# Conditioning weights read in blocks of 128 rows by 2048 columns in place of blocks of 1024 rows by 256 columns

## The edit

Each `w_ada` is now three groups of 2048 columns, and a group is eight chunks of 128 rows by all 2048 columns, one transfer of 1 MB each. For a chunk PE does four matmuls of 32 x 512 (`row_sums`), one for each column group of the array; they add up in one bank over the eight chunks. After the eighth there is one copy of the whole bank to `line` (128 x 512), four turns (`row_turns`) and one bias (`side_bias`). A stage with two groups uses the same bank for both: ahead of the second group's first sums PE waits for `rows_biased`, which VectorE counts after the first one's bias.

The sides are dealt out anew. Conv has group 1 of the first layer (8 chunks), attention group 2 and group 0 of the first latent layer (16); `group_norm`, `rms_modulate` and `route` have none, and `keep_warm` matmuls stand there in their place. In latent layer 0 the window stage has group 1 of its own layer and group 0 of the next (16), the query stage group 2 (8); in layer 1 each has one (8 and 8). The two expert pieces that `route` loaded are loaded in `rms_modulate` (`late_pieces`).

```diff
-MODS = 6 * D // CW
-FRONT1, FRONT2 = 8, 8
-ENDS, SPLIT1 = 13, 17
-SIDES2 = 3, 6
-SIDES1 = {"conv": (8, 12), "attention": (12, 24)}
+MODW = KC * CW
...
-        "fold": (i[:, None] % 32 == np.arange(2)[None, :]).astype(f),
-        "pick": (i[:, None] == 32 * np.arange(4)[None, :]).astype(f),
+        "pick": (i[:, None] == (32 * np.arange(4)[:, None] + np.arange(2)[None, :]).reshape(1, 8)).astype(f),
...
+        def add_rows(a, group):
+            for k in range(KC):
+                plan.append([((slice(0, 1), slice(0, MODW)), a[:, k:k + 1, MODW * group:MODW * group + MODW])])
+                shape.append((1, MODW))
...
+        add_rows(rows(d["w_ada"][0]), 1)
+        add_rows(rows(d["w_ada"][0]), 2)
+        add_rows(rows(d["w_ada_2"][0]), 0)
...
+            add_rows(rows(d["w_ada_2"][l]), 1)
+            if l + 1 < LAYERS:
+                add_rows(rows(d["w_ada_2"][l + 1]), 0)
+            add_rows(rows(d["w_ada_2"][l]), 2)
...
+    def plan_rows(self, groups, bank):
...
+        chunks = [(group, k) for group in groups for k in range(KC)]
...
+        self.next_use += len(chunks)
+        return dict(first=first, chunks=chunks, bank=self.bank[bank], pieces=len(chunks) + 3 * len(groups))
...
+    def row_sums(self, pe, side, x):
...
+        (_, nv, _), k = side["chunks"][x]
+        n, cond, bank = side["first"] + x, self.cond if nv == 1 else self.cond_pair, side["bank"]
+        w, landed = self.slot(n)
+        if k == 0 and x > 0:
+            pe.wait_ge(self.rows_biased.sem, self.rows_biased.at(x // KC))
+        pe.wait_ge(self.landed[n % SLOTS], landed)
+        for g in range(4):
+            mm = self.nc.tensor.matmul(bank[32 * g:32 * g + 32, :], cond[:, k, :], w[:, 0, 512 * g:512 * g + 512],
+                                       start=(k == 0), stop=(k == KC - 1), skip_group_check=True)
...
+    def row_turns(self, pe, side, x):
...
+        out = side["bank"][:, 0:16 * nv].rearrange("p (g j v) -> p j g v", j=4, v=nv)
+        pe.wait_ge(self.rows_taken.sem, self.rows_taken.at(x // KC + 1))
+        for j in range(4):
...
+        mm.then_inc(self.rows_turned.sem, self.rows_turned.one())
...
+        copy(self.line[:, :], side["bank"]).then_inc(self.rows_taken.sem, self.rows_taken.one())
...
+        for x, (_, k) in enumerate(side["chunks"]):
+            self.row_sums(pe, side, x)
             yield
-        self.side_last(pe, side)
-        yield
+            if k == KC - 1:
+                yield
+                self.row_turns(pe, side, x)
+                yield
...
-            if step % 4 == 2:
-                self.side_copy(dve, self.nc.vector.tensor_copy, side, step // 4)
+        for x, (_, k) in enumerate(side["chunks"]):
             yield
-        self.side_bias(dve, side)
-        yield
+            if k == KC - 1:
+                self.side_copy(dve, self.nc.vector.tensor_copy, side, x)
+                yield
+                yield
+                self.side_bias(dve, side, x)
+                yield
 
     def out_project(self, width, vectors, scaled, sums=False, ahead=None):
...
-                for step in range(8):
-                    self.side_step(pe, side, step)
+                for x in range(4):
+                    self.row_sums(pe, side, x)
...
-                for step in range(8, 4 * side["chunks"]):
-                    self.side_step(pe, side, step)
-                self.side_last(pe, side)
+                for x in range(4, KC):
+                    self.row_sums(pe, side, x)
...
+                self.keep_warm(self.bank[6], 6, 512)
...
-                for step in range(4):
-                    self.side_step(pe, side, step)
+                self.keep_warm(self.bank[4], 2, 512)
...
-                self.keep_warm(self.bank[4], 2, 512)
-                for step in range(4, 4 * side["chunks"]):
-                    self.side_step(pe, side, step)
-                self.side_last(pe, side)
...
+    def late_pieces(self, sp):
+
+        for j in range(SHARED, SHARED + RINGED):
+            counter, value = self.free_at[self.n_moe - SLOTS + 2 * (j - SHARED) + 1]
+            sp.wait_ge(counter.sem, value)
+            self.moe_load(sp, j, j % 2)
+        self.moe_load(sp, EARLY[3], EARLY[3] % 2)
...
-            for step in range(4):
-                self.side_step(pe, side, step)
-            self.keep_warm(self.bank[7], 1, 512)
+            self.keep_warm(self.bank[7], 2, 512)
             pe.wait_ge(self.xhi_ready.sem, self.xhi_ready.at(4))
             first_bias(0)
-            for step in range(4, 8):
-                self.side_step(pe, side, step)
...
+        side = self.plan_rows([(f"b_ada{l}", 2, 1)] + [(f"b_ada{l + 1}", 2, 0)] * (l + 1 < LAYERS), 7)
...
+        side = self.plan_rows([(f"b_ada{l}", 2, 2)], 7)
```

More of the change, by code:

```diff
@@ L457, in plan_sides @@
-    def plan_sides(self, parts):
-        first, count = self.next_use, 0
-        for bias, x0, x1 in parts:
-            for x in range(x0, x1):
-                count += 1
-                self.done_at.append(0)
-                self.free_at.append((self.rows_summed, self.rows_summed.count + count))
-        self.next_use += count
-        return dict(first=first, columns=[x for _, x0, x1 in parts for x in range(x0, x1)], chunks=count, biases=parts,
-                    nv=2, sums=self.bank[7][:, 0:CW], turned=self.bank[7][:, CW:CW + 4 * MODS])
@@ L489, in side_step @@
-    def side_step(self, pe, side, step):
-        x, quarter = step // 4, step % 4
-        nv, n = side["nv"], side["first"] + x
-        w, landed = self.slot(n)
-        cond = self.cond if nv == 1 else self.cond_pair
-        if quarter == 0:
-            if x > 0:
-                pe.wait_ge(self.rows_taken.sem, self.rows_taken.at(x))
-                self.side_turn(side, x - 1)
-            pe.wait_ge(self.landed[n % SLOTS], landed)
-        if quarter < 2:
-            mm = self.row_sums(side["sums"], cond, w, range(4 * quarter, 4 * quarter + 4))
-        if quarter == 1:
-            mm.then_inc(self.rows_summed.sem, self.rows_summed.one())
@@ new lines, in side_bias @@
+    def side_bias(self, dve, side, x):
+        (bias, nv, group), _ = side["chunks"][x]
+        dve.wait_ge(self.rows_turned.sem, self.rows_turned.at(x // KC + 1))
+        self.nc.vector.tensor_tensor(
+            self.mod[:, 2 * group:2 * group + 2, :, 0:nv].rearrange("p i c v -> p (i c) v"),
+            side["bank"][:, 0:16 * nv].rearrange("p (i v) -> p i v", v=nv),
+            self.vec(bias)[:, 16 * group:16 * group + 16].unsqueeze(2).to_broadcast([P, 16, nv]), ALU.add)\
+            .then_inc(self.rows_biased.sem, self.rows_biased.one())
@@ L694, in rms_modulate, with _ @@
         rstd = self.stat[:, 0, 0:S]
-        side = self.plan_side(SIDES2, "b_ada0", 2) if ahead else None
         with self.stage() as block:
-            if side:
-                @block.sync
-                def _(sp):
-                    ahead(sp)
-                    self.refill(sp, side["chunks"])
+            @block.sync
+            def _(sp):
+                ahead(sp)
             @block.vector
@@ L1502, in _ @@
             def _(sp):
-                self.refill(sp, side["chunks"])
+                self.refill(sp, len(side["chunks"]))
             @block.tensor
@@ L1545, in _ @@
                     .then_inc(self.act_ready.sem, self.act_ready.one())
-                for x in range(0, side["chunks"]):
-                    self.side_copy(act, nc.scalar.copy, side, x)
+                self.side_copy(act, nc.scalar.copy, side, KC - 1)
             @block.vector
@@ L1649, in _ @@
                         .then_inc(self.act_ready.sem, self.act_ready.one())
-                for x in range(1, side["chunks"]):
-                    self.side_copy(act, nc.scalar.copy, side, x)
     def experts(self):
@@ L1923, in scalar @@
                     e.then_inc(self.act_ready.sem, self.act_ready.one())
-            for x in range(side["chunks"]):
-                self.side_copy(act, nc.scalar.copy, side, x)
         return dict(b2_loaded=self.n_loaded + 16, sync=sync, tensor=tensor, ranked=ranked, item_tables=item_tables, vector=vector, scalar=scalar)
```

121 lines of the change are left out of this document (25 added, 96 removed).

## The program it belongs to

```
def hybrid_layer(x, c, ..., w_ada, b_ada, ...):
    mod = (jax.nn.silu(c) @ w_ada + b_ada).reshape(b, N_MOD, 1, d)
    shift1, scale1, gate1, shift2, scale2, gate2 = (mod[:, i] for i in range(N_MOD))
    h = rms_norm(x, norm1_g) * (1 + scale1) + shift1
...
def second_block(x, c, ctx, c_ctx, w_ada, b_ada, ...):
    for l in range(DEPTH_2):
        mod = (silu_c @ w_ada[l] + b_ada[l])[:, None, :]
        mod_c = silu_cc @ w_ada[l] + b_ada[l]
        sh1, sc1, g1, sh2, sc2, g2 = jnp.split(mod, 6, axis=-1)
        sh1c, sc1c, g1c, sh2c, sc2c, g2c = jnp.split(mod_c, 6, axis=-1)
```

## The kernel as it stood

| | us |
|---|---|
| median of three runs | 2445.2 (2442.72 to 2449.12) |
| the profiled execution | 2442.0 |
| its span in the trace | 2440.2 |
| PE busy | 2296.3 (94%) |
| VectorE busy | 954.5 (39%) |
| ScalarE busy | 640.9 (26%) |
| GpSimd busy | 114.0 (5%) |

### One profiled run, no edit

The page is one execution under the profiler, slowest core; times in us unless marked ns, Lnnn a source line. Parts: engine busy times, 40 slices in busy tenths (PEclk is TensorE's granted clock), DMA queues, the critical chain, the costliest instruction groups (busy, mean ns, idle before and its releaser), DMA issues. The chain is left out here.

```text
span 2440.2 us, 34018 instructions
## 1 busy us (share of the span) xinstructions
PE 2296.3 (94%) x13940; PEld 1484.1 (61%) x13940; DVE 954.5 (39%) x1759; ACT 640.9 (26%) x1028; POOL 114.0 (5%) x133
## 2 busy tenths in 40 slices
PE   7998999999999999999999998999999999889998
PEld 4867444333444434444478555678888877558997
DVE  3455322211111111111233666654344454657654
ACT  3343111100000001000142444342121253444433
POOL 0200000000000000000000023200000100111001
PEclk9999999999999999999999999999999999989999
DMA  9667799999999999999823533232332324535652
GB/s 339 160 222 266 276 406 428 428 429 428 427 429 428 428 429 429 428 428 429 331 95 126 173 127 116 69 104 66 116 104 78 104 84 137 162 116 139 189 169 91
DMA packets 257003, 606.01 MB, mean 248 GB/s; under 512 B 9696, under 2 KB 219616, under 8 KB 231296
## 3 DMA queue, kind: packets, MB, share of 16 engines
q1 hardware_dynamic: 256896, 604.48, 65.4%
HBM read 603.40 MB, written 1.05 MB: 248 GB/s over the span
## 5 line engine op out<-in xcount | busy, mean ns | idle before, releaser
L2020 PE MATMUL banks<-moe_ring,moe_x 128*64 128x512 f32 (+1 forms) x1920 | 352.7, 611 | 42.0 <-DMA moe_ring<-in_w_mlp 42.0
L2020 PEld LDWEIGHTS banks<-moe_ring,moe_x 128*64 128x64 f32 (+1 forms) x1920 | 116.9, 129 | 266.3 <-issue 265.6
L2232 DVE SCALAR_TENSOR_TENSOR res<-banks,mod,res 128x256 f32<-128x256 f32 x136 | 59.5, 479 | 519.2 <-PE banks L2041 501.3
L2586 PE MATMUL banks<-ff_xhi,ff_whi 128*128 128x512 f32 (+1 forms) x704 | 238.7, 339 | 7.1 <-DVE ff_xlo L2482 6.4
L2586 PE MATMUL banks<-ff_xhi,ff_wlo 128*128 128x512 f32 (+1 forms) x704 | 237.7, 338 | 0.0
L2586 PE MATMUL banks<-ff_xlo,ff_whi 128*128 128x512 f32 (+1 forms) x704 | 237.5, 337 | 0.0
L568 DVE TENSOR_TENSOR ff_wlo<-ring,ff_whi 128x2048 fp32r<-128x2048 f32 (+2 forms) x72 | 152.0, 2112 | 97.4 <-ACT ff_whi L559 94.9
L2125 ACT COPY moe_x<-banks 128x256 f32<-128x256 f32 x68 | 25.4, 373 | 596.8 <-PE banks L1980 596.8
L559 ACT CAST ff_whi<-ring 128x2048 fp32r<-128x2048 f32 (+2 forms) x72 | 126.8, 1761 | 124.8 <-PE banks L2618 118.3
L2586 PEld LDWEIGHTS banks<-ff_xhi,ff_whi 128*128 128x128 f32 x704 | 134.3, 191 | 23.9 <-DVE ff_xlo L2482 6.2
L2586 PEld LDWEIGHTS banks<-ff_xhi,ff_wlo 128*128 128x128 f32 x704 | 134.3, 191 | 14.0
(11 more groups left out here) (444 smaller groups left out, 3551.5 us busy)
## 6 DMA issues: line engine op xcount, KB each, us to landing
moe_ring<-in_w_mlp SPq DMA_DIRECT2D x128, 2048.0 KB, 17.1
ring<-in_w_mlp SPq DMA_DIRECT2D x64, 2048.0 KB, 15.7
ring<-in_w_ada SPq DMA_DIRECT2D x128, 512.0 KB, 4.6
ring<-in_w_ffn_in SPq DMA_DIRECT2D x88, 512.0 KB, 5.1
ring<-in_w_in SPq DMA_DIRECT2D x60, 512.0 KB, 4.7
ring<-in_w_out SPq DMA_DIRECT2D x24, 512.0 KB, 4.3
ring<-in_w_ffn_out SPq DMA_DIRECT2D x32, 384.0 KB, 3.2
front<-in_w_ada SPq DMA_DIRECT2D x8, 1024.0 KB, 15.3
```

The source lines that it names most:

```text
L2020: mm = nc.tensor.matmul(u_bank[o][c:c + n_cols, :], x[:, 2 * kk + r, c:c + n_cols], self.moe_piece(2 * kk + m)[:, at:at + 512], start=Fals ...
L2232: return nc.vector.scalar_tensor_tensor(r, source, self.mod[:, 5, d, 0:1], r, ALU.mult, ALU.add)
L2586: mm = nc.tensor.matmul(bank[:, 0:width], w[:, k, :], xp[:, k, :], start=(k == 0 and term == 0), stop=(k == KC - 1 and term == 2))
```

## Timing with the edit

Change in run time: -0.62%.

The changed kernel takes 2431.04 us (median of six runs, 2427.1 to 2434.92); the kernel before, in six runs beside it, 2446.1. The ratio is 0.9938, 95% interval 0.9923 to 0.9952: 15 us faster. The forecast was 2429.4. A second set of runs, beside twenty of the kernel before, gave 0.9959 (0.9945 to 0.9973), 10 us; so 10 to 15.

What follows compares the result with a forecast made beforehand. PE was taken to be nearest to full in the joint latent stages; first layer +2.3, latent layers -20.1, clock +2 gave -15.8, so 2442.0 became 2426.2, plus 3.2 for the median 2429.4. Eight in ten: 2418 to 2444.

Steps and rivals of the forecast that it cites:

- the 2 added back for the clock: Four joint latent stages: PE waits more, so one more 3.4 us half-clock stretch; 2 us added to the sum.
- One of the prediction's own signs of being wrong: Wrong if query stages keep their length, PE waits for attention's row blocks, or transposes and attention start at half clock.
- The expert layer passes shifts on: Expert layer: its end is its stream's start (280.47) plus a fixed time, so earlier shifts pass one for one.
- The price of a block: Conditioning: a row block's sums 1.06 us, a group's turns 1.05; eight blocks 9.5 us instead of 14.7.
- Conv, +6: Conv stage: four late row blocks load 2.5 us apart, so it ends 5.0 to 6.8 us later; 6 taken.
- rival (b): First layer's loads: each row block pays its fixed 2.0 us alone, 4.5 a block; median 2438.4; chance 0.12.
- The rest of the first layer: Stages after conv: attention 1 us less, group_norm 0.6 less, rms_modulate 1.6 less, route 0.5 less.
- Second windows and second queries: Joint stages of latent layer 1: 7.8 us less in the window stage, 2.9 less in the query stage.
- First windows: Window stage of latent layer 0: three quarters of 4.7 us PE time and 1.4 waits, 4.6 less.
- First queries: Query stage of latent layer 0: 0.45 of 10.6 us PE time realised, 4.8 less.
- rival (a): Joint stages: chains hold them, freed PE time becomes waits, some 5 us saved; median 2442.5; chance 0.16.
- rival (c): Joint stages: less filler, more PE waits, eight more half-clock stretches (13.6 us); median 2456; slower side 0.10, nearly all this.

Runs made afterwards that it cites:

- first layer alone: First layer of the changed kernel with the latent layers of the kernel before; 2441.39 us, ratio 1.0003 to the kernel before.
- the swap: Changed kernel with one group moved in latent layer 0: window stage 8 row blocks, query stage 16; 2425.07 us, ratio 0.9931 to the kernel before.
- The bare kernel: Changed kernel without the sums of six of group 2's eight row blocks in both query stages (2-column matmuls instead); 2427.66 us in one run.
- latent layers alone: Latent layers of the changed kernel with the first layer of the kernel before; 2430.78 us, ratio 0.9945 to the kernel before.

## Review

### Why the prediction was right, and where it was not

**The time** came out within 2 us of the forecast, but not by all the right terms. The stages of the traces sum to less than the forecast's -15.8: 2.5 to 4.2 more in the first layer and 13.8 less in the latent layers, some -10 to -11. That is what the second measurement gives (-10); the 15 of the first is not accounted for by them, so that it lies so near the forecast is partly luck. Two terms of the latent layers were too large by 7.6 together, one too small by 2, and the 2 added back for the clock were not needed in the sum. One of the prediction's own signs of being wrong was seen: the first query stage kept its length.

**The expert layer passes shifts on.** Right: from the start of the stream to the next projection it takes 940.1 to 942.2 in every kernel, whether the stream starts at 273 or at 294. The stretches between the listed stages vary by some 2 us from trace to trace.

**The price of a block.** Right: 1.07 us of sums and about 1.05 of turns a group, as in the opening.

**Conv, +6.** Right in size and in kind: 6 to 7 more with the head at full clock. The spacing of the late blocks was 2.48 to 2.49 as taken; the first landed 4.9 after its issue where 4.5 was forecast. With a spacing of 2.49 instead of 4.5 rival (b) is out. The figure of 6.15 us for 1 MB, which the Trainium skill gives in "DMA: Bandwidth & Descriptors", section "Bandwidth", for transfers issued from GpSimd, does not hold for loads of SyncE that queue behind each other here.

**The rest of the first layer.** Attention 1.2 less (1 forecast) and `rms_modulate` 1.8 less (1.6) were right, route 1.9 less (0.5) was too cautious. Missed: `group_norm` is 0.4 to 2 longer instead of 0.6 shorter, and `out_project` 1.5 longer, where nothing was forecast, in seven of the eight traces with the changed first layer. Its first matmuls run at half clock (228.8 to 232.2 in the changed kernel's trace), a stretch that lay inside the warming of `group_norm`'s end before. From the start of conv to the start of the stream it is 171.7 before, and 174.2 to 175.9 in three traces of the changed first layer whose conv head ran at full clock: 2.5 to 4.2 more, 2.3 forecast.

**Second windows and second queries.** 7.3 less (7.8 forecast) and 4.7 to 5.1 less (2.9). PE's waits for VectorE's line copy, are gone from both. The clock helped: half clock fell by two stretches in the first of them and by one in the second. At 1.6 each that is 3.2 and 1.6 (an estimate), so the closeness of the 7.8 is partly luck; against "first layer alone" it is 5.7.

**First windows: the step that was mis-sized is the PE time that goes.** 4.6 less was forecast, three quarters of 4.7 of PE time and 1.4 of waits; 1.4 came, and nothing against "first layer alone" (73.5). PE holds most of the stage, as the swap shows, so the mechanism stands. But PE was only 1.1 us less busy (71.56 to 70.49). Its sums and turns of before:

```profile
1343.50:1418.60 75.10, 15.52 (x204) 4.67 (x200) 0.98 0.56 183
1343.50:1418.60 75.10, 7.47 (x52) 7.10 (x52) 0.98 0.56 183
```

They went from 23.0 to 20.0, by 3.0 instead of 4.7, and the stage's own warming got longer. What was not seen is the end of the stage in the changed kernel (timeline, PE and VectorE):

```profile
1415.31 0.69 PE L1183 MATMUL banks<-tables,b2a_probs 128*128 128x128 f32 x4 [1.94 <-ACT b2a_turned L1254]
...
1416.74 1.88 PE L472 MATMUL banks<-tables,line 128*128 128x8 f32 x8
...
1420.23 5.30 PE L506 MATMUL banks<-tables 128*128 128x512 f32 x8
...
1420.67 0.29 DVE L1230 TENSOR_TENSOR h<-h,banks 128x128 f32<-128x128 f32 x1
```

The sums end at 1413.4; PE waits 1.94 for ScalarE, and from 1416.7 to 1423.5 runs at half clock. In it lie the second group's turns, 1.88 instead of 1.06, and the stage's own four warming matmuls, 5.30 instead of the 3.7 that they took before, with VectorE done at 1420.96 and no main work left. All seven traces whose window stage has 16 row blocks and the warming have this stretch at this place. The two with column blocks have none here; their stage is 73.5 without any half clock in it ("first layer alone") and 75.1 with one stretch elsewhere. So the last row block ends 12.6 us ahead of the stage's end, where the last column block ended 5.5 ahead, and the clock took back 2.4 in these two rows alone. That the sparse tail brings the half clock is argued from the place; it was not tested alone.

**First queries: the step that failed.** 4.8 less was forecast as 0.45 of 10.6; 0.4 to 0.6 came (2.0 to 2.2 against "first layer alone"). The 10.6 were right. Sums and turns of before, and the turns after (the sums are shown above, 9.07):

```profile
1418.60:1528.40 109.80, 14.10 (x176) 4.06 (x176) 0.95 0.33 107
1418.60:1528.40 109.80, 6.82 (x44) 6.39 (x44) 0.95 0.33 107
1425.90:1535.30 109.40, 0.95 (x8) 1.05 (x8) 0.92 0.24 78
```

20.9 became 10.0. The failed step is the share, 0.45: PE's time went, but what it freed did not come through. PE as a whole was only 6 to 7.4 less busy (87.64, again 89.15, from 95.06), since other matmuls ran longer at half clock, 17 us of it against 10.2, and the rest became waits. PE's longest waits in the stage (us in all, times, longest):

```profile
PE banks L3032 <- DVE stat L3104: 4.5, 2, 3.8
PE banks L1193 <- POOL b2g_spread L1267: 3.8, 1, 3.8
```

and what stands ahead of and behind the second of them in the timeline:

```profile
1464.11 2.60 POOL L2886 TENSOR_SCALAR gs_keys<-gl_k,tables 128x256 f32<-128x256 f32 x2 [0.47 <-PE banks L3003]
...
1466.68 9.56 POOL L2891 TENSOR_TENSOR gs_keys<-gl_k,gl_levels 128x768 f32<-128x768 f32 x4
...
1476.21 4.57 POOL L2946 TENSOR_TENSOR b_tok<-gl_near,gl_cum 128x512 f32<-128x512 f32 x4
...
1481.16 0.77 PE L1193 MATMUL banks<-tables,b2g_spread 128*128 128x128 f32 x2 [3.85 <-POOL b2g_spread L1267]
1481.86 1.98 PE L1198 MATMUL banks<-b2g_turned,b_tok 128*64 128x128 f32 x16
1483.76 1.61 PE L461 MATMUL banks<-ring,cond_pair 128*32 128x512 f32 x8
1485.31 0.70 PE L1166 MATMUL banks<-b_qk 64*128 64x256 f32 x4
```

against before:

```profile
1476.10 0.46 PE L1243 MATMUL banks<-tables,b2g_spread 128*128 128x128 f32 x2 [0.59 <-POOL b2g_spread L1317]
1476.49 1.09 PE L1248 MATMUL banks<-b2g_turned,b_tok 128*64 128x128 f32 x16
1477.51 0.70 PE L1216 MATMUL banks<-b_qk 64*128 64x256 f32 x4
```

Counted from the start of the stage (1425.95 and 1418.63), PE is 3.0 us ahead of before 46 us into it. Two things take that back.

- GpSimd goes from the streams' keys (2.60 and 9.56) to the fine set (4.57) and only then to the pairs' spread, one chain of 17 us once L3003 has released it. PE came to the spread early and waited 3.85 where it had waited 0.59. At the spread it is still 2.3 ahead (55.2 against 57.5), so this wait took 0.8. That is rival (a), in part.
- Behind the spread PE runs at half clock, where it ran at full clock before (1.98 against 1.09), and a whole row block of 1.61 now stands ahead of the pairs' scores (L1166), where nothing stood. At the scores PE is 0.5 behind (59.4 against 58.9). The bare kernel bears on it: there the row block at this place takes 0.27, the wait for GpSimd stays (3.66), and the scores start 57.6 into the stage.

A second stretch of half clock later in the stage (1495.2 to 1498.6; in the second trace 1506.5 to 1509.9) has no counterpart before. Two such stretches at 1.6 are 3.2 of the 4.8 forecast (an estimate); the prediction took one more for all four stages together. A stretch that lies where PE waits anyway cost next to nothing: "latent layers alone" has one less than the changed kernel's first trace, at 52 to 55 us into the stage, ahead of the spread, and takes 109.2 where that took 109.4. What the stage would be at the clock of before was not tested by itself.

**The clock, rival (c).** Not on the whole. The prediction counted ten half-clock stretches of 3.4 us in the four stages before and forecast one more. There were eleven before: the last of them, the first row below, ends the second query stage and was not counted. In both traces of the changed kernel they come to eleven again. Two of its windows stand below that row:

```profile
2192.30:2195.70 3.40, 3.40 (x6) 1.28 (x4) 2.02 (x1) 3.40 (x6) 0.00 (x0) 0.50 0.01 2
...
1416.70:1423.50 6.80, 6.80 (x24) 4.45 (x23) 2.49 (x6) 0.00 (x0) 0.00 (x0) 0.50 0.13 57
1474.70:1484.90 10.20, 6.35 (x36) 3.87 (x34) 1.34 (x4) 3.70 (x9) 6.55 (x7) 0.50 0.00 0
```

But they moved: three more lie in the first two stages and three fewer in the last two, so the clock took from the gain in layer 0 and added to it in layer 1. In the tail of the first window stage the half clock follows PE's wait of 1.94 for ScalarE and some small matmuls. The rule of the Trainium skill ("TensorE: Matmul & The Clock Gate", section "HAM oscillation — how this bites in real kernels"), that waits between bursts let the clock fall, is in keeping with that place; no run here tested it there.

### What to carry to other kernels

Filler has a price by its place: moving the same 9.5 us of PE work took 9.0 and 4.8 off a stage that PE holds (some 6 in both when the clock is counted out, an estimate) and put 3.7 and 3.6 on one where PE has idle time. So look for the stage with idle PE before you look for cheaper filler. A cheaper form of the work is worth its saving only as far as PE is the last to arrive: list who is next (here a 17 us chain on GpSimd), and what stands on PE between that wait and the next work that others wait for. Read the granted clock of each stage beside its length, since one stretch of 3.4 us more or less is worth up to 1.6 us here. Larger blocks need their loads ahead: a short stage with eight blocks and four of them in the ring waits for the other four one load at a time.

### What the runs showed of the hardware

The granted clock of one and the same stretch of instructions is not the same in every execution: in eight of thirteen traces the conv stage's head fell to half clock after 2 to 3 us of small matmuls, in five it did not before 11 us, and the stage with equal instructions took 26.7 or 18.8. A single pair of traces can therefore differ by 8 us where the kernels do not. In three stages of unchanged instructions, one stretch of 3.4 us at half clock more or less made 1.6 us. Loads of 1 MB with 8 KB packets landed 2.48 to 2.49 us apart when queued, and the first of a row 4.9 after its issue.
